# Normalisation additions from GpSimd to VectorE, and another order of routing and shared expert in a mixture-of-experts layer

## The diff under test

Both additions of the mixing loop go from GpSimd to VectorE. `h2a` is written in the permuted order by the scaling itself (its rows of constants are stored permuted), so that the second addition reads and writes in order. In the loop `route_a(t - 2)` moves behind the normalisation of tile t, and `route_b` falls one tile further back. GpSimd only scatters slots. The shared expert's gate/up products alternate between two banks and run one tile ahead; the last ranks, routings, transposes and tables are placed at other shared tiles. ScalarE's order follows.

```diff
         def rank_at(t):
-            return bank(7)[:, NE * t:NE * (t + 1)] if t < 8 else bank(t - 4)[:, 0:NE]
+            return bank(7)[:, NE * t:NE * (t + 1)] if t < 8 else bank(5)[:, NE * (t - 8):NE * (t - 7)]
+        def gate_up_bank(t):
+            return 2 + 2 * (t % 2)
...
@@ GpSimd
-            LAG = 4
             pool.wait_ge(tab_init, 16)
             for t in range(NT):
-                r, c = slice(0, ROWS[t]), t // (SEQ // P)
-                if t >= LAG:
-                    pool.wait_ge(slots_s, t - LAG + 1)
-                    scatter_slots(t - LAG, 0, TOPK // 2)
...
-                pool.tensor_tensor(xf(t)[r, :], xf(t)[r, :], tmpf[r, :], ALU.add).then_inc(x1_s, 1)
-                if t >= LAG:
-                    scatter_slots(t - LAG, TOPK // 2, TOPK)
...
-                pool.tensor_tensor(h2p[t % 2][r, :].rearrange("p (k q) -> p q k", k=KD),
-                                   junkf[r, :].rearrange("p (q k) -> p q k", k=KD),
-                                   rowsb[r, 2, c, :].rearrange("p (q k) -> p q k", k=KD), ALU.add).then_inc(h2_s, 1)
-            for t in range(NT - LAG, NT):
                 pool.wait_ge(slots_s, t + 1)
                 scatter_slots(t, 0, TOPK)
...
@@ VectorE, rows of constants (kind 2 likewise)
                     if kind == 1:
-                        dve.scalar_tensor_tensor(row, row, 1.0, grow, ALU.add, ALU.mult).then_inc(row_s, 1)
+                        link(dve.tensor_tensor(acc[c], sums_c, brow, ALU.add))
+                        dve.scalar_tensor_tensor(by_k, acc[c].rearrange("p (q k) -> p q k", k=KD), 1.0,
+                                                 grow.rearrange("p (q k) -> p q k", k=KD), ALU.add, ALU.mult).then_inc(row_s, 1)
...
@@ VectorE, mixing loop
             for t in range(NT):
                 r, c = slice(0, ROWS[t]), t // (SEQ // P)
-                if t >= 2:
-                    route_a(t - 2)
                 if t == NT - 1:
                     sh_x(0)
...
+                dve.tensor_tensor(xf(t)[r, :], xf(t)[r, :], tmpf[r, :], ALU.add).then_inc(x1_s, 1)
                 if t == NT - 1:
                     sh_x(1)
-                if t >= 3:
-                    route_b(t - 3)
-                if t == NT - 1:
-                    sh_acts(0)
+                if t >= 4:
+                    route_b(t - 4)
...
-                dve.scalar_tensor_tensor(junkf[r, :], xf(t)[r, :], r2[r, t:t + 1], rowsb[r, 1, c, :],
+                dve.scalar_tensor_tensor(junkf[r, :].rearrange("p (k q) -> p k q", k=KD),
+                                         xf(t)[r, :].rearrange("p (q k) -> p k q", k=KD), r2[r, t:t + 1],
+                                         rowsb[r, 1, c, :].rearrange("p (k q) -> p k q", k=KD),
                                          ALU.mult, ALU.mult).then_inc(h2a_s, 1)
...
+                dve.tensor_tensor(h2p[t % 2][r, :], junkf[r, :], rowsb[r, 2, c, :], ALU.add).then_inc(h2_s, 1)
+                if t == NT - 1:
+                    sh_acts(0)
+                    sh_x(2)
+                if t >= 2:
+                    route_a(t - 2)
...
@@ VectorE, shared expert
-            sh_act_rest(0)
-            route_b(NT - 3)
-            for t in range(1, NT - 1):
-                sh_acts(t)
-                sh_x(t + 1)
+            for t in range(NT - 1):
                 sh_act_rest(t)
+                if t + 1 < NT - 1:
+                    sh_acts(t + 1)
+                if t + 3 < NT:
+                    sh_x(t + 3)
+                if t == 0:
+                    route_b(NT - 4)
+                    route_a(NT - 2)
                 if t == 1:
-                    route_a(NT - 2)
+                    route_b(NT - 3)
+                    route_a(NT - 1)
                 if t == 2:
-                    route_a(NT - 1)
+                    route_b(NT - 2)
                 if t == 3:
-                    route_b(NT - 2)
                     route_b(NT - 1)
+                    tables_a()
...
@@ TensorE
-                    if t >= 3:
-                        rank(t - 3)
+                    if t >= 4:
+                        rank(t - 4)
...
             sh_in(0)
+            sh_in(1)
             logits(NT - 2)
-            rank(NT - 3)
+            rank(NT - 4)
             pe.wait_ge(res_s, NT)
             for t in range(1, NT):
                 sh_t(t - 1)
-                sh_in(t)
+                if t < NT - 1:
+                    sh_in(t + 1)
+                if t == 1:
+                    h2_t(NT - 1)
                 if t == 2:
                     logits(NT - 1)
+                    rank(NT - 3)
                 if t == 3:
                     rank(NT - 2)
+                if t == 4:
                     rank(NT - 1)
                     rank(NT)
```

More of the change, by code:

```diff
@@ L479, in rank_at, with h2t_ps @@
         def rank_at(t):
-            return bank(7)[:, NE * t:NE * (t + 1)] if t < 8 else bank(t - 4)[:, 0:NE]
+            return bank(7)[:, NE * t:NE * (t + 1)] if t < 8 else bank(5)[:, NE * (t - 8):NE * (t - 7)]
+        def h2t_ps(t):
+            at_t = pair(4).rearrange("p (k n) -> p k n", k=KD) if t < NT - 1 else bank(5).rearrange("p (k n) -> p k n", k=KD)
+            return at_t[:, :, 0:ROWS[t]]
+        def gate_up_bank(t):
+            return 2 + 2 * (t % 2)
         def xt_ps(t):
@@ L755, in scatter_slots @@
                                             bounds_check=slot_bound, oob_is_err=False).then_inc(tab_st, 16)
-            LAG = 4
             pool.wait_ge(tab_init, 16)
             for t in range(NT):
-                r, c = slice(0, ROWS[t]), t // (SEQ // P)
-                if t >= LAG:
-                    pool.wait_ge(slots_s, t - LAG + 1)
-                    scatter_slots(t - LAG, 0, TOPK // 2)
-                pool.wait_ge(x_in[t], 32)
-                pool.wait_ge(res_s, t + 1)
-                pool.tensor_tensor(xf(t)[r, :], xf(t)[r, :], tmpf[r, :], ALU.add).then_inc(x1_s, 1)
-                if t >= LAG:
-                    scatter_slots(t - LAG, TOPK // 2, TOPK)
-                pool.wait_ge(h2a_s, t + 1)
-                if t >= 2:
-                    pool.wait_ge(h2_st[t % 2], 16 * (t // 2))
-                    pool.wait_ge(h2t_mm, t - 1)
-                pool.tensor_tensor(h2p[t % 2][r, :].rearrange("p (k q) -> p q k", k=KD),
-                                   junkf[r, :].rearrange("p (q k) -> p q k", k=KD),
-                                   rowsb[r, 2, c, :].rearrange("p (q k) -> p q k", k=KD), ALU.add).then_inc(h2_s, 1)
-            for t in range(NT - LAG, NT):
                 pool.wait_ge(slots_s, t + 1)
@@ L939, in h2t_copy @@
                 act.wait_ge(h2t_mm, t + 1)
-                act.activation(hT[:, :, P * t:P * t + ROWS[t]],
-                               pair(4).rearrange("p (k n) -> p k n", k=KD)[:, :, 0:ROWS[t]], ACT.Copy).then_inc(h2t_s, 1)
+                act.activation(hT[:, :, P * t:P * t + ROWS[t]], h2t_ps(t), ACT.Copy).then_inc(h2t_s, 1)
             def round_x(t):
@@ L962, in sh_silu @@
                     act.wait_ge(sha_s, t)
-                act.activation(sgs[r, :], bank(2)[r, 0:DE], ACT.Silu).then_inc(shs_s, 1)
-                act.activation(ups[r, :], bank(2)[r, DE:2 * DE], ACT.Copy).then_inc(shs_s, 1)
+                src = bank(gate_up_bank(t))
+                act.activation(sgs[r, :], src[r, 0:DE], ACT.Silu).then_inc(shs_s, 1)
+                act.activation(ups[r, :], src[r, DE:2 * DE], ACT.Copy).then_inc(shs_s, 1)
             for t in range(NT):
@@ L979, in _ @@
                 act.activation(junkf[r, :], pair(2 * (t % 2))[r, :], ACT.Square, accum_out=ss1[r, t:t + 1]).then_inc(ssm_s, 1)
+                act.wait_ge(msm_s, t + 1)
+                act.activation(r1[r, t:t + 1], ss1[r, t:t + 1], ACT.Sqrt).then_inc(sqm_s, 1)
                 if t >= 1:
                     h2t_copy(t - 1)
[L982 to L987, removed]
-                if t == NT - 1:
-                    sh_silu(0)
                 act.wait_ge(x1_s, t + 1)
@@ L993, in _ @@
                 act.activation(r2[r, t:t + 1], ss2[r, t:t + 1], ACT.Sqrt).then_inc(sqx_s, 1)
+                if 1 <= t < 4:
+                    act.wait_ge(wsh_s, 48)
+                    act.activation(sh_hi(t - 1), sh_raw(t - 1), ACT.Copy).then_inc(wsh_hi, 1)
+                if t == NT - 1:
+                    sh_silu(0)
             def round_gate_up(e):
@@ L1018, in xt_copy @@
                 act.activation(xTh, pair(6).rearrange("p (k n) -> p k n", k=KD), ACT.Copy).then_inc(xt_s, 1)
-            sh_at_copy(0)
             round_x(2)
@@ L1023, in _ @@
             for t in range(1, NT):
+                sh_at_copy(t - 1)
+                if t >= 2:
+                    sh_tail(t - 2)
                 sh_silu(t)
-                if t == NT - 1:
-                    xt_copy(0)
-                sh_tail(t - 1)
+                if t + 2 < NT:
+                    round_x(t + 2)
                 if t == 1:
@@ L1031, in _ @@
                     sigmoid(NT - 1)
[L1032 to L1035, removed]
```

(83 more changed lines are left out.)

## The computation

```python
mix = jnp.concatenate([pool, attn], axis=-1) @ w_out
x = x + gt_m * rmsnorm(mix, norm_gains[1])
h = (rmsnorm(x, norm_gains[2]) * (1 + sc_f) + sh_f).reshape(B * T, D)
ffn = routed_moe(h, w_router, router_bias, w_gate, w_up, w_down) + swiglu(h, ws_gate, ws_up, ws_down)
x = x + gt_f * rmsnorm(ffn.reshape(B, T, D), norm_gains[3])
...
# routed_moe: sigmoid scores, group-limited top 6, each token sorted into its experts' blocks of 128 rows
# swiglu: (silu(h @ wg) * (h @ wu)) @ wd
```

## The kernel as it stood

| what | value |
| --- | --- |
| time, median of 3 runs (lowest to highest) | 1441.27 us (1436.18 to 1441.74) |
| profiled execution: its own time, its span | 1441.16 us, 1439.4 us |
| busy over the span: PE, DVE, ACT, POOL | 92%, 62%, 52%, 40% |
| 342 to 399 us: PE, DVE, POOL busy of 57 us | 53.92, 46.99, 28.56 |
| 399 to 449 us: PE, DVE, POOL busy of 50 us | 45.05, 42.68, 33.30 |
| 449 to 494 us: PE, DVE, POOL busy of 45 us; granted clock | 42.18, 28.56, 21.39; 0.93 |
| 494 to 535 us: PE, DVE, POOL busy of 41 us; granted clock | 38.31, 16.53, 17.40; 1.00 |
| chain that ended last, shares of the span | PE 54%, DMA 19%, DVE 10%, issue 6%, ACT 4%, POOL 2% |

### Its profile

The page is one execution under the profiler, slowest core; times in us unless marked ns, Lnnn a source line. Parts: engine busy times, 40 slices in busy tenths (PEclk is TensorE's granted clock), DMA queues, the critical chain, the costliest instruction groups (busy, mean ns, idle before and its releaser), DMA issues.

```text
span 1439.4 us, 25691 instructions
## 1 busy us (share of the span) xinstructions
PE 1324.5 (92%) x5756; PEld 917.1 (64%) x5757; DVE 899.3 (62%) x1401; ACT 744.9 (52%) x1063; POOL 572.1 (40%) x359
## 2 busy tenths in 40 slices
PE   7999997899998999999999999999999999999950
PEld 2467654445445777777677677777777777777730
DVE  3566666916887646767667675677665456677616
ACT  4200006725334436666667674677655456676623
POOL 1100000013666522646455565455554555556530
PEclk9999999999999999999999999999999999999975
DMA  9944404042221636998999999889998788899855
GB/s 342 305 160 160 149 14 122 1 161 88 89 81 45 234 109 254 347 320 320 326 292 337 318 343 304 274 290 334 332 292 290 205 233 287 279 342 308 269 143 215
DMA packets 94697, 335.16 MB, mean 233 GB/s; under 512 B 24241, under 2 KB 26389, under 8 KB 69828
## 3 DMA queue, kind: packets, MB, share of 16 engines
q1 hardware_dynamic: 55720, 279.39, 51.8%
q0 software_dynamic: 38656, 55.16, 18.0%
q10 hardware_dynamic: 284, 0.16, 0.1%
HBM read 306.64 MB, written 62.32 MB: 256 GB/s over the span
## 4 chain that ended last, share of the span: by engine, by line
PE 54%; DMA 19%; DVE 10%; issue 6%; ACT 4%; POOL 2%; SPq 2%; DVEq 1%; ACTq 0%; POOLq 0%
DMA y_acc<-arena,idxs 14%; PE ps L1730 10%; PE ps L1732 9%; PE ps L1731 9%; PE ps L1589 7%; PE ps L1830 6%; PE ps L1810 3%; PE ps L1683 3%; DMA raw<-in_w_up_dram 3%; DMA arena<-in_w_ada_dram 2%; SPq L558 1%; PE ps L1594 1%; PE ps L1821 1%; POOL arena L766 1%; PE ps L1564 1%
## 5 line engine op out<-in xcount | busy, mean ns | idle before, releaser
L796 POOL DMA_INDIRECT y_acc<-arena,idxs x166 | 293.0, 1765 | 335.3 <-DMA y_acc<-arena,idxs 238.1
L498 DVE TENSOR_TENSOR lo_ring<-raw,hi_gate_up (+1 forms) x128 | 287.6, 2289 | 120.6 <-ACT hi_gate_up L999 82.8
L1730 PE MATMUL ps<-hi_gate_up,xTh 128*128 x664 | 266.3, 401 | 4.8 <-issue 2.6
L999 ACT ACTIVATE hi_gate_up<-raw (+1 forms) x128 | 238.1, 1908 | 62.8 <-issue 35.4
L1732 PE MATMUL ps<-hi_gate_up,xTl 128*128 x664 | 259.9, 391 | 0.0
L1731 PE MATMUL ps<-lo_ring,xTh 128*128 x664 | 259.7, 391 | 0.0
L787 POOL DMA_INDIRECT arena<-h_rows,idxg x86 | 160.4, 1866 | 83.8 <-DVE idxg L1439 53.3
L1830 PE MATMUL ps<-raw,aT 128*128 x332 | 157.9, 598 | 2.6 <-ACT aTh L1059 2.6
L1730 PEld LDWEIGHTS ps<-hi_gate_up,xTh 128*128 128x128 f32 x664 | 125.1, 188 | 34.5 <-issue 10.3
L1731 PEld LDWEIGHTS ps<-lo_ring,xTh 128*128 128x128 f32 x664 | 124.8, 188 | 25.5
L1732 PEld LDWEIGHTS ps<-hi_gate_up,xTl 128*128 128x128 f32 x664 | 124.7, 188 | 24.9
(11 more groups left out here) (254 smaller groups left out, 1917.7 us busy)
## 6 DMA issues: line engine op xcount, KB each, us to landing
raw<-in_w_gate_dram SPq DMA_DIRECT2D x64, 1024.0 KB, 7.0
raw<-in_w_up_dram SPq DMA_DIRECT2D x64, 1024.0 KB, 10.2
raw<-in_w_down_dram SPq DMA_DIRECT2D x64, 1024.0 KB, 9.2
arena<-in_w_ada_dram SPq DMA_DIRECT2D x32, 512.0 KB, 6.4
arena<-in_x_prompt_dram SPq DMA_DIRECT2D x16, 512.0 KB, 7.2
arena<-in_w_ada_dram SPq DMA_DIRECT2D x3, 2048.0 KB, 16.7
x_rows<-arena SPq DMA_DIRECT2D x8, 512.0 KB, 2.9
h_rows<-arena SPq DMA_DIRECT2D x8, 512.0 KB, 2.6
```

What stands on the lines that cost most here:

```text
L498: return eng.tensor_tensor(lo_of(e, m), raw_of(e, m), hi_of(e, m).bitcast(F32), ALU.subtract)
L796: pool.indirect_dma_start(out=y_acc[h], out_offset=bass.IndirectOffsetOnAxis(ap=idxs[b][:, 0:1], axis=0), in_=yw[b][:, HALF[h]], in_offset ...
L999: act.activation(hi_of(e, m), raw_of(e, m), ACT.Copy).then_inc(round_gu, 1)
L1730: pe.matmul(out, at_h[:, k, :], w_h, start=first, stop=False)
```

## Forecast, written ahead of the run

VectorE was taken to bound the mixing loop; some 10 and 2 us from the tiles, 8 to 10 us from the order and 1 to 3 us later made about 22 us, about 20 reaching the end: 1421 us, range 1411 to 1435.

## Measured

The kernel now needs 0.57% less time.

The changed kernel takes 1433.69 us (median of 13 runs, 1428.37 to 1439.52); the kernel before, run beside it, took 1440.32 us (13 runs, 1436.18 to 1443.15). The medians lie 6.6 us apart, 0.46%. The ratio of the runs is 0.9943, with a 95% interval of 0.9926 to 0.9961, which is 5.6 to 10.7 us. So the kernel is faster, clear of the noise, and some 20 us were forecast.

The account below looks back on a forecast made before the run.

Parts of the forecast that it names:

- some 20 us were forecast: Whole kernel: of about 22 us earlier start of the experts, about 20 us were let through to the end.
- The mixing loop is bound by VectorE, which works almost without a gap; one tile takes 16.55 us.: Mixing loop from the third tile on: VectorE sets the pace, 16.55 us from one residual product to the next.
- 10 us from 1.6 us less per tile, and 2 us from the first two tiles: Mixing loop: 1.6 us less per tile, some 10 us over tiles three to eight, perhaps 2 us over the first two.
- 1.1 and 2.05 us saved, 1.2 us added: Each tile on VectorE: first addition gives back about 1.1 us, second adds 1.2 us, 2.05 us of GpSimd collision go.
- 8 to 10 us from the new order: Before the shared stage: tile 6's routing moves behind the ninth tile's normalisation, so the first shared product starts 8 to 10 us earlier.
- 1 to 3 us from two banks and spread ranks in the shared stage: From the first shared product on, TensorE is nearly full, so two banks and spread ranks give 1 to 3 us at most.
- The experts begin 22 us earlier: Start of the expert loop: all savings before it together make the experts begin about 22 us earlier.
- Nearly all of the earlier start reaches the end: Expert loop: TensorE, accumulation and weight stream all start with it, so about 20 us reach the end.
- The way to a slower kernel, of some 1446 us: Mixing loop: strided normalisation costs another 1.3 us, collision loss stays; tiles take some 18.3 us, nine lose 15 us; slower had 0.06.
- the collision loss: Routing in each tile: an eight-element VectorE addition lasts 2.28 us beside GpSimd's second addition, losing about 2.05 us of VectorE.
- The time of 1421 us, with a range from 1411 to 1435 us: Whole kernel: predicted time 1421 us, range 1411 to 1435 us.
- faster by over 0.5%: Whole kernel: chance 0.85 of this outcome, against 0.09 for within 0.5% and 0.06 for slower.

## Looking back

### Why the change gave a third of the forecast

The main cause: TensorE set the length of the changed mixing loop. It was busy for 144.25 of the loop's 144.26 us. With three subtractions taken off VectorE, 6.3 us of its work, the loop stayed at 144.25 us; with 31 us of matrix products added to TensorE the changed loop grew by 30.9 us, and the loop of before by 19.9 us to the same 175 us. Before the change TensorE had waited for only 8.4 of the loop's 155.4 us. The loop became 11.2 us shorter: the 8.4 us of waits, 1.6 us that 16 records took longer at a lower granted clock behind one of them (8.67 against 7.11 us), and 1.2 us that were not traced to one place.

- "The mixing loop is bound by VectorE, which works almost without a gap; one tile takes 16.55 us." This is the step that failed. It was so for part of the loop before, but the prediction set no second limit. A tile's 16 products in TensorE are 32 records of 0.433 us, 13.9 us, and with 0.9 us of transposes and 1.7 us of router products a tile costs 16.5 us on TensorE, hardly less than on VectorE. The busy times before the change said so: TensorE was busy for 53.92 of 57 us and 45.05 of 50 us in the two stretches. VectorE was clearly the slower one in three tiles only, in which it also makes a remainder of the shared expert's weights (2.29 us): from one residual product to the next it needed 18.6 to 19.1 us there. After these three TensorE waited 3.5 us for the slots, and it waited once more, 4.6 us, in front of the shared stage.
- 10 us from 1.6 us less per tile, and 2 us from the first two tiles. The 1.6 us are less than the terms given for them (1.1 and 2.05 us saved, 1.2 us added, so 1.95 us), and nothing says why. The mechanism was right: the additions take 1.22 to 1.23 us on VectorE, the routing's small addition fell from 2.28 to 0.17 us, and the distance between late tiles fell from 16.55 to about 15.2 us. The scaling with a stride was not in the sum and took 0.8 us more. These savings were not worth their own size in the time, since TensorE took over the bound.
- 8 to 10 us from the new order. It was added to the saving above, as if both could be had. They share one ceiling: loop and order together gave 11.2 us, of which the additions alone gave 9.1 us (155.43 to 146.36 us), and the order 2.1 us more. The wait in front of the shared stage, which the order was to remove, fell from 4.6 to 0.4 us by the additions alone.
- 1 to 3 us from two banks and spread ranks in the shared stage. The stage did become 3.2 us shorter, but 2.6 us of that came with the additions alone, without the banks and ranks. Before, TensorE had waited 4.6 us ahead of this stage and ran its first products at a granted clock of 0.50, the 1.2 GHz level; in the changed kernel it came to the stage from unbroken work and stayed at 1.00, 2.4 GHz. Before:

```profile
449.40:455.40 6.00, 6.00 (x14) 4.73 (x15) 4.75 (x6) 1.40 (x2) 4.07 (x2) 0.50 0.00 0
```

After:

```profile
442.00:448.00 6.00, 6.00 (x29) 4.94 (x28) 5.17 (x9) 2.62 (x7) 0.00 (x0) 1.00 0.20 44
```

In the same 6 us there are 14 records against 29, and with the additions alone TensorE also had a clock of 1.00 here. The kernel before with four more products per tile on TensorE, which also came to the stage without a pause, needed 83.9 us for it with one bank and the old order, where the changed kernel needed 84.8 us.
- The experts begin 22 us earlier. By the traces it was 10.6 us: 11.2 us from the loop and 3.2 us from the shared stage, less 3.8 us by which the loop began later. The constants are 1 to 3 us of that: their writes take 1.95 us with a stride and 1.23 us without, and the prediction had no term for them. The rest of the late start is scatter between executions, as far as is known.
- Nearly all of the earlier start reaches the end. That held: with four more products per tile on TensorE the experts began 22.3 us (changed kernel) and 19.6 us (kernel before) later than before, and the medians were 22.8 and 17.5 us longer. Of earlier starts, 8.6 us with the additions alone became 9.0 us, and 8.3 us with less work on VectorE became 11.9 us. The 10.6 us of the change became 6.6 us in the medians, with an interval of 5.6 to 10.7 us. The difference is within what single executions scatter: the first product of the loop lay between 293.9 and 300.1 us in seven traces, and the same 84 blocks took 836.9 to 849.2 us in six.
- The way to a slower kernel, of some 1446 us: the scaling at 1.3 us more, and the collision loss staying. The stride cost 0.8 us, and the loss went.
- The time of 1421 us, with a range from 1411 to 1435 us. The 1433.69 us lie inside the range, near its upper end, but that is luck: the working that led to the range counted savings that TensorE's own work does not allow. Whether the kernel is faster by over 0.5%, which was given 0.85, is not settled: the interval is 0.4 to 0.7%.

The collision also struck beside the first addition: the VectorE operation that writes the slots took 1.44 us there and 0.17 us in the changed kernel. VectorE waited 1.2 us for ScalarE right behind it, so it lay off the path.

The collision agrees with the Trainium skill, page "SBUF — State Buffer", section "SBUF: two separate sides". By it a VectorE operation with two operands in SBUF and a GpSimd operation that reads SBUF exclude each other for a whole instruction; the trace agrees, with 2.28 us beside GpSimd's addition and 0.17 us without it. The same page, section "Door 1: The DMA port swizzle", says that accesses that leave a 16-byte line each time pay a penalty. The stride here is 32 bytes, and the trace has 2.08 us against 1.28 us; the page gives no size.

### What to carry to other kernels

Before summing savings on the busiest engine of a loop, add up what each other engine must do in one round, and take the time that the next busiest one waits as a first measure of what can be had, with what those waits cost behind them. Here 8.4 us of TensorE's waits stood against a forecast of 20 us; the loop gained 11.2 us, and the shared stage 3.2 us, most of it by starting at the higher clock. Two remedies for the same wait do not add, so try the simpler one alone; here moving the two additions gave the whole measurable gain. A permutation that is moved into another operation is not free: look at what the strided form takes, and at whether its preparation lies on the path.

### What the runs showed that was not expected

- A float32 product of 128x128 by 128x512 leaves two records of TensorE at a distance of 0.433 us, 0.867 us for the product. 36 more products added 72 records and 30.9 us in the loop that TensorE bounds.
- On VectorE a float32 operation on 128x1024 elements takes 2.07 to 2.10 us instead of 1.28 us when it reads with a stride of eight elements, and 1.95 us instead of 1.23 us when it writes with one of 128.
- The wait of 4.6 us in front of the shared stage was paid twice: after it TensorE ran at a granted clock of 0.50, 1.2 GHz, for some 6 us, with 14 records where the changed kernel has 29.
